# Delta net: a new order of a turn's work, its first and last turns rebuilt, and attention scores contracted over 128 rows

### What does this kernel compute?

```python
# layer 0: 8 heads of 64
scores = einsum('znqhd,znkhd->znhqk', qb, kk) * (HEAD_DIM ** -0.5)
...
# layer 1: 8 heads of 128, h = RMSNorm(x), 520 tokens
z = h @ w_in                                  # 1024 x (3*1024 q,k,v + 1024 gate + 8 b + 8 a)
qkv, new_conv = _short_conv(qkv, conv_hist, w_conv)        # 4 taps, then silu
q = _l2norm(q) * (GDN_DK ** -0.5); k = _l2norm(k)
beta = jax.nn.sigmoid(b_raw)
g = -jnp.exp(a_log) * jax.nn.softplus(a_raw + dt_bias)
...
gc = jnp.cumsum(chunks(g), axis=-1)
tinv = triangular_solve(eye + strict(kb @ k.T * decay), eye)
u = tinv @ vb; w = tinv @ (kb * jnp.exp(gc)[..., None])
def step(s, xs):                              # one chunk after the other
    v_new = ui - wi @ s
    o = qd @ s + ai @ v_new
    s = s * gl[..., None, None] + jnp.einsum('bhck,bhcv->bhkv', kd, v_new)
    return s, o
...
o = o * lax.rsqrt(jnp.mean(o * o, axis=-1, keepdims=True) + RMS_EPS) * norm_w * silu(gate)
y = o @ w_out
```

### Which lines change?

- Attention: q of the even head keeps its 64 rows in its tile with zeros in the other 64, and q of the odd head goes to a tile of its own with zeros in the first 64. Scores contract over all 128 rows of k's tile. The decode q is turned back by two small products, one of each tile.
- Before the first turn: beta is made on ScalarE as exp(-ln(1 + exp(-b))) where VectorE had an addition and a reciprocal. The scalings of the first two weight products and the conversion of the third weight tile come between or ahead of the gate rows' steps; the fourth weight tile is asked for ahead of the store and spread of the gate rows. The turning of the gate rows to columns stands at the end of turn 0.
- Turn 0 runs the third weight tile's product whole, ahead of the turning; turn 1 runs a whole product (six sixths) first. The last turn spreads sixths 14 to 19 around the sums of squares.
- Every turn: other orders on VectorE (kn, qn earlier, taps split two and two around the inversion levels, decode rows ahead of qg, kb and kbg), on ScalarE (squares of k and q at the end of the turn before, first level ahead of a tap), and on TensorE (a level ahead of chunk 3's output).
- The decay of the decode state, one multiplication of 128x1024 on GpSimd, becomes eight of 128x128 on ScalarE.

```diff
-            "act": ["wab_hi", "exp_b", "exp_sp", "ln_sp", "exp_a"],
-            "dve": ["wab_lo", "ab", "beta1", "beta", "dt", "abs", "sp", "nega", "g", "cum",
+            "act": ["wab_hi", "exp_a", "exp_b", "ln_b", "exp_sp", "ln_sp", "beta"],
+            "dve": ["wab_lo", "nega", "ab", "dt", "abs", "sp", "g", "cum",
...
                 load_c(n0 + 2)
+                if it == 0:
+                    load_c(n0 + 3)
                 if g_on:
                     if it == 0:
                         sp.wait_ge(pre["dve"].sem, pre["dve"].at("cum"))
+                        sp.wait_ge(pre["act"].sem, pre["act"].at("beta"))
                         sp.dma_start(scratch[:], rows[0:64]).then_inc(rows_out_done, 16)
                         sp.wait_ge(rows_out_done, 16)
-                        sp.wait_ge(pre["dve"].sem, pre["dve"].all())
+                        sp.wait_ge(pre["pe"].sem, pre["pe"].at("chist1"))
                     spread_rows(it)
                 if a_on:
                     sp.wait_ge(ga["act"].sem, ga["act"].at("z_v", ha))
                     sp.dma_start(o["conv_prompt"][0, 0].rearrange("i (r h m) -> h i r m", r=3, m=P)[ha], z_rows[0:3]).then_inc(zr_stored, 16)
                     sp.dma_start(o["conv_sample"][0, :, CONV - 2].rearrange("b (r h m) -> h b r m", r=3, m=P)[ha], z_rows[3:11]).then_inc(zr_stored, 16)
-                load_c(n0 + 3)
+                if it:
+                    load_c(n0 + 3)
...
-                rows_h = slice(HD * (h % 2), HD * (h % 2) + HD)
+                q = q_odd[:, h // 2 % 2] if h % 2 else zT[:, qkv_slot(h // 2, 0)]
...
-                    aux[:, b % 2, 0:(b + 1) * P], zT[rows_h, qkv_slot(h // 2, 0), b * P:(b + 1) * P],
-                    zT[rows_h, qkv_slot(h // 2, 1), 0:(b + 1) * P], start=True, stop=True))
+                    aux[:, b % 2, 0:(b + 1) * P], q[:, b * P:(b + 1) * P], zT[:, qkv_slot(h // 2, 1), 0:(b + 1) * P], start=True, stop=True))
...
-                    for r in range(3):
+                    nc.tensor.matmul(acc[0:NS, 3, 0:HD], zT[:, qkv_slot(p, 0), SEQ:T], ident[:, 0:HD], start=True, stop=True)
+                    nc.tensor.matmul(acc[0:NS, 3, HD:P], q_odd[:, p % 2, SEQ:T], ident[:, HD:P], start=True, stop=True)
+                    for r in (1, 2):
...
-            pe.wait_ge(pre["dve"].sem, pre["dve"].at("cum"))
-            for c in range(QB):
-                tr = nc.tensor.transpose(aux[:, 2, c * 64:(c + 1) * 64], rows[0:64, c * P:(c + 1) * P], ident[0:64, 0:64])
-            R.done("rows_turned", tr)
-            pe.wait_ge(pre["dve"].sem, pre["dve"].at("tokcols"))
...
+                done = set()
+                if it == 0:
+                    tail_rows(G, it, "q", n0, 0)
+                    for j in range(12, 18):
+                        weights_product(j)
+                    tail_rows(G, it, "k", n0 + 1, 1)
+                    pe.wait_ge(pre["dve"].sem, pre["dve"].at("cum"))
+                    pe.wait_ge(pre["act"].sem, pre["act"].at("beta"))
+                    for c in range(QB):
+                        tr = nc.tensor.transpose(aux[:, 2, c * 64:(c + 1) * 64], rows[0:64, c * P:(c + 1) * P], ident[0:64, 0:64])
+                    R.done("rows_turned", tr)
+                    return
+                if it == 1:
+                    for j in range(6):
+                        weights_product(j)
+                        done.add(j)
                 weights_product(0)
...
+                level_p(2)
                 chunk_o(3)
-                level_p(2)
...
+                if not a_on:
+                    for j in (14, 15):
+                        weights_product(j)
                 out_sums()
-                weights_product(14)
+                if a_on:
+                    weights_product(14)
                 level_t(4)
                 if g_on:
                     tail_rows(G, it, "k", n0 + 1, 1)
-                weights_product(15)
+                if a_on:
+                    weights_product(15)
+                else:
+                    for j in (16, 17, 18, 19):
+                        weights_product(j)
                 level_p(5)
                 outer()
                 level_t(5)
-                weights_product(16)
-                if a_on:
+                if a_on:
+                    weights_product(16)
...
+            convert(N_IN_C + 2, 0, N_IN_C // 2 + 1)
+            act.wait_ge(acol_in, 32)
+            R.done("exp_a", nc.scalar.activation(acol[32:40, 2:3], acol[32:40, 0:1], ACT.Exp))
             act.wait_ge(pre_dve.sem, pre_dve.at("ab"))
             R.done("exp_b", nc.scalar.activation(abt[0:8, 0], ab[0:8], ACT.Exp, scale=-1.0))
+            act.wait_ge(R.sem, R.at("exp_b"))
+            R.done("ln_b", nc.scalar.activation(abt[0:8, 0], abt[0:8, 0], ACT.Ln, bias=one_col[0:8]))
             act.wait_ge(pre_dve.sem, pre_dve.at("abs"))
             R.done("exp_sp", nc.scalar.activation(abt[32:40, 1], abt[32:40, 1], ACT.Exp))
             act.wait_ge(R.sem, R.at("exp_sp"))
             R.done("ln_sp", nc.scalar.activation(abt[32:40, 1], abt[32:40, 1], ACT.Ln, bias=one_col[32:40]))
-            R.done("exp_a", nc.scalar.activation(acol[32:40, 2:3], acol[32:40, 0:1], ACT.Exp))
+            act.wait_ge(pre["pool"].sem, pre["pool"].at("rows_zero"))
+            act.wait_ge(R.sem, R.at("ln_b"))
+            R.done("beta", nc.scalar.activation(rows[0:8], abt[0:8, 0], ACT.Exp, scale=-1.0))
...
+            def decayed(hb):
+
+                act.wait_ge(s_read, 16 * hb + 16)
+                act.wait_ge(gb["pe"].sem, gb["pe"].at("dx", hb))
+                for b in range(NS):
+                    B.done(f"s_dec{b}", nc.scalar.activation(s_in[:, b], s_in[:, b], ACT.Copy, scale=sm[:, 5, b:b + 1]))
...
-                    wait(gg["act"], "silu_k", ha)
-                    A.done("sq_k", nc.scalar.activation(sqg[:, 1], y[:, 1], ACT.Square))
                     act.wait_ge(spread_in[ha % 2], 32 * (ha // 2) + 32)
                     if ha:
                         wait(ga["dve"], "keep_c", ha - 1)
                     A.done("egb", nc.scalar.activation(egb[:], gcb[:, ha % 2], ACT.Exp))
+                v_new(0)
+                if a_on:
+                    factor("k", 1)
                     if b_on:
                         wait(ga["pe"], "turn_v", hb)
                         wait(ga["dve"], "dvb", hb)
                     last_tap(A, "v", 2, ha, n0 - 1)
-                    factor("k", 1)
-                v_new(0)
                 if it >= 1:
                     convert_c(n0 + 1)
                 if a_on:
@@ -1439,16 +1478,17 @@
                     A.done("edk", nc.scalar.activation(edk[:], edk[:], ACT.Exp))
                 v_new(1)
                 if a_on:
-                    A.done("sq_q", nc.scalar.activation(sqg[:, 0], y[:, 0], ACT.Square))
                     rows_out(A, "v", 2, ha, n0 - 1)
+                v_new(2)
+                if a_on:
                     factor("q", 0)
-                v_new(2)
-                convert_c(n0 + 2)
+                if it:
+                    convert_c(n0 + 2)
+                level(1)
...
+                    decayed(hb)
...
+                    for name, r in (("k", 1), ("q", 0)):
+                        wait(G, f"silu_{name}", it)
+                        G.done(f"sq_{name}", nc.scalar.activation(sqg[:, r], y[:, r], ACT.Square))
...
+                if n % 3 == 0 and n < 12:
+                    even, odd = slice(0, HD), slice(HD, P)
+                    bank = accv(in_a_bank(n))
+                    dve.wait_ge(acc_full, n + 1)
+                    A.done(f"q_even{n // 3}", nc.vector.tensor_tensor(halves(zT[even, in_a_slot(n)]), bank[even], halves(rstd[even]), ALU.mult))
+                    nc.vector.tensor_tensor(halves(q_odd[odd, n // 3 % 2]), bank[odd], halves(rstd[odd]), ALU.mult).then_inc(acc_read, 1)
+                else:
+                    scaled(zT[:, in_a_slot(n)], n, in_a_bank(n))
+
+            dve.wait_ge(up["pe"].sem, up["pe"].all())
+            A.done("q_zero0", nc.vector.memset(zT[HD:P, qkv_slot(0, 0)], 0.0))
+            A.done("q_zero1", nc.vector.memset(zT[HD:P, qkv_slot(1, 0)], 0.0))
+            A.done("q_zero2", nc.vector.memset(q_odd[0:HD], 0.0))
...
+            own(ppool, "zc")
+            scaled(zc[:, 0, CONV - 1:], N_IN_C, 0)
+            own(pact, "exp_a")
+            R.done("nega", nc.vector.tensor_scalar(acol[32:40, 3:4], acol[32:40, 2:3], -1.0, None, ALU.mult))
             own(ppe, "ab")
             R.done("ab", nc.vector.tensor_tensor(halves(ab[0:64]), aux[0:64, 2:4, 0:TH], halves(rstd[0:64]), ALU.mult))
 
-            own(pact, "exp_b")
-            R.done("beta1", nc.vector.tensor_scalar(abt[0:8, 0], abt[0:8, 0], 1.0, None, ALU.add))
-            own(R, "beta1")
-            own(ppool, "rows_zero")
-            R.done("beta", nc.vector.reciprocal(rows[0:8], abt[0:8, 0]))
-
-            dve.wait_ge(acol_in, 32)
+            own(R, "ab")
```

(106 more changed lines are left out.)

30 lines of the change are left out of this document (14 added, 16 removed).

### Where does the old version spend its time?

One profiled execution on the slowest core, in us unless ns is written; L12 is line 12 of the kernel. 1 busy time (PEld: TensorE's weight loads), 2 busy tenths in 40 slices (PEclk: granted clock), 3 DMA queues, 4 the chain that ended last, 5 costly groups with the idle time before them and its releaser, 6 DMA issues.

```text
span 1616.9 us, 29010 instructions
## 1 busy us (share of the span) xinstructions
PE 1508.2 (93%) x11780; PEld 1450.7 (90%) x11780; DVE 819.8 (51%) x1238; ACT 530.3 (33%) x839; POOL 136.0 (8%) x130
## 2 busy tenths in 40 slices
PE   6999999999999999969888888988999999999997
PEld 5788889999999999968778787888899999999997
DVE  5455555444344345576666656566544443443443
ACT  4222223322222123444424442443434222221224
POOL 3000242100000000210101010010020000000002
PEclk8899999999999999989989989999999999999999
DMA  6333413653454322232212221212223332333222
GB/s 175 76 90 88 118 52 105 193 196 97 162 169 148 95 82 75 68 86 64 67 29 81 67 67 29 81 53 57 78 79 91 90 97 85 92 90 95 87 78 92
DMA packets 242709, 150.57 MB, mean 93 GB/s; under 512 B 5116, under 2 KB 238225, under 8 KB 242340
## 3 DMA queue, kind: packets, MB, share of 16 engines
q1 hardware_dynamic: 240992, 145.06, 30.8%
q0 software_dynamic: 1312, 4.26, 0.9%
q10 hardware_dynamic: 332, 0.24, 0.1%
HBM read 140.20 MB, written 26.50 MB: 103 GB/s over the span
## 4 chain that ended last, share of the span: by engine, by line
PE 82%; DVE 9%; ACT 3%; issue 3%; DMA 1%; SPq 0%; ACTq 0%; POOL 0%; DVEq 0%
PE acc L665 49%; PE acc L926 8%; PE acc L726 5%; PE aux L1024 5%; DVE w_lo L1589 1%; PE aux L760 1%; PE aux L784 1%; PE aux L1010 1%; PE aux L1005 1%; PE aux L1085 1%; PE aux L1093 1%; PE aux L1070 1%; DVE qg L2034 1%; ACT w_hi L1212 1%; DVE kbg L2035 1%
## 5 line engine op out<-in xcount | busy, mean ns | idle before, releaser
L1589 DVE TENSOR_TENSOR w_lo<-w_raw,w_hi 128x1024 fp32r<-128x1024 f32 x200 | 256.3, 1282 | 135.2 <-ACT w_hi L1212 129.8
L1212 ACT ACTIVATE w_hi<-w_raw 128x1024 fp32r<-128x1024 f32 x200 | 209.7, 1049 | 180.3 <-PE acc L665 148.4
L665 PE MATMUL acc<-h_hi,w_hi 128*128 128x260 f32 x1456 | 191.7, 283 | 5.0 <-ACT h_hi L1224 4.2
L665 PE MATMUL acc<-h_lo,w_hi 128*128 128x260 f32 x1456 | 191.6, 284 | 0.7 <-DVE h_lo L1596 0.7
L665 PE MATMUL acc<-h_hi,w_lo 128*128 128x260 f32 x1456 | 189.6, 283 | 0.0
L665 PEld LDWEIGHTS acc<-h_hi,w_hi 128*128 128x128 f32 x1456 | 181.4, 189 | 6.7 <-ACT h_hi L1224 5.4
L665 PEld LDWEIGHTS acc<-h_lo,w_hi 128*128 128x128 f32 x1456 | 182.3, 190 | 1.5 <-DVE h_lo L1596 1.5
L665 PEld LDWEIGHTS acc<-h_hi,w_lo 128*128 128x128 f32 x1456 | 181.1, 189 | 0.0
L665 PE MATMUL acc<-g_hi,w_hi 128*128 128x260 f32 x896 | 119.1, 283 | 9.1 <-ACT g_hi L1251 5.2
L2152 POOL TENSOR_TENSOR ssum<-ssum,sq 128x520 f32<-128x520 f32 x40 | 56.2, 1406 | 840.4 <-issue 726.8
L665 PEld LDWEIGHTS acc<-g_hi,w_hi 128*128 128x128 f32 x896 | 111.6, 188 | 11.5 <-ACT g_hi L1251 6.4
(11 more groups left out here) (318 smaller groups left out, 2109.5 us busy)
## 6 DMA issues: line engine op xcount, KB each, us to landing
w_raw<-in_w_ffn_gate SPq DMA_DIRECT2D x44, 512.0 KB, 3.9
w_raw<-in_w_ffn_up SPq DMA_DIRECT2D x44, 512.0 KB, 3.8
w_raw<-in_w_ffn_down SPq DMA_DIRECT2D x32, 512.0 KB, 4.2
w_raw<-in_w_in_c SPq DMA_DIRECT2D x32, 512.0 KB, 4.2
w_raw<-in_w_in_a SPq DMA_DIRECT2D x16, 512.0 KB, 4.1
w_raw<-in_w_ffn_down SPq DMA_DIRECT2D x16, 384.0 KB, 3.4
w_raw<-in_w_out_a SPq DMA_DIRECT2D x8, 512.0 KB, 4.0
s_in<-in_state_gdn SPq DMA_DIRECT2D x8, 512.0 KB, 4.2
```

The lines of the kernel that those rows point to most:

```text
L665: last = nc.tensor.matmul(acc[:, 2 * pair + b, 0:TH], w[:, slot, k * P:(k + 1) * P], x[:, k, b * TH:(b + 1) * TH], start=part == 0 and k == 0,
L1212: nc.scalar.activation(w_hi[:, slot], w_raw[:, slot], ACT.Copy).then_inc(w_hi_made, 1)
L1589: nc.vector.tensor_tensor(w_lo[:, slot], w_raw[:, slot], w_hi[:, slot].bitcast(F32), ALU.subtract).then_inc(w_lo_made, 1)
```

### What were the times without the change?

| | |
|---|---|
| median of 3 runs | 1623.27 us (1617.62 to 1629.69) |
| profiled execution, time | 1618.9 us |
| profiled execution, span | 1616.9 us |
| TensorE matmuls busy | 1508.2 us, 93% |
| VectorE busy | 819.8 us, 51% |
| ScalarE busy | 530.3 us, 33% |
| GpSimd busy | 136.0 us, 8% |
| granted TensorE clock, mean | 0.964 |
| chain that ended last | TensorE 82%, VectorE 9%, ScalarE 3%, issue 3% |

### What was expected?

TensorE was taken to bound the kernel, with its idle time and low-clock time to be won. The terms 11 + 7 + 7 + 5 + 2 + 1 = 33 us gave 1590 us, range 1568 to 1611.

### Did it help?

New time over old: 0.9563, so faster.

The changed kernel takes 1553.23 us (median of 8 runs, 1550.1 to 1554.51) against 1623.67 us: ratio 0.9563, 95% interval 0.9546 to 0.958, 70 us less. The forecast was 1590 us within 1568 to 1611, so the direction is right and the size too small: 33 us were forecast and 70 measured, outside the range. The profiled execution spans 1549.1 us against 1616.9; TensorE's matmuls were busy 1480.4 us (96%), the mean granted clock was 0.973.

What follows compares the result with a forecast made beforehand.

Steps and rivals of the forecast that it cites:

- 7 for the decode rows: Steady turns: out-sums waited 9.6 us for the decode rows; placing these ahead of the gate products on VectorE wins 7 us.
- 7 at the inversion levels: Inversion levels waited 18.6 us for VectorE, 11.0 for ScalarE; split taps and earlier kn, qn products win 7 us.
- 5 of clock: Delta net's h_lo matmuls took 318 ns against 284 in the feed-forward part; less idle time wins back 5 us.
- Moving the state's decay from GpSimd to ScalarE is off the path: Decode state's decay: its move to ScalarE was called off the path and given no time in the sum.
- may keep the clock up a little: Attention: scores over 128 rows with a zeroed half take the same columns; 1 us net, the least certain term.
- The first turn: Two whole weight products fill TensorE's idle stretch: about 9 us of idle and 2 us of low clock, 11 us.
- the two whole weight products cover, taken as 27 us: First turn: 96 matmuls of about 0.28 us each, some 27 us, put into the stretch where TensorE idled.
- The 2 us of clock: First turn: about 2 us of low clock go, as part of its 11 us.
- The last turn: Last turn of the delta net: its rearranged pieces win 2 us.

### Why the forecast had the direction and not the size

- **The steady turns are the main term: forecast 19 us (7 for the decode rows, 7 at the inversion levels, 5 of clock), measured 48.2 us over seven turns (376.2 to 328.0).** The step that failed is the pricing by the three largest waits in the list, each cut by a part. TensorE's idle time there fell by 32 us, and its waits say where: the decode rows' 9.6 us went whole, the levels' 28.9 us (for VectorE's sums and ScalarE's copies together) became 14.6, and 8.4 us of waits for ScalarE's chunk copies (4.7 and 3.7 us in the list), which were not in the sum at all, went whole. Busy time fell by another 16.4 us for the same 2401 matmuls, at a granted clock of 0.95 for 0.93; about half of it goes with the clock (the weight loads took 8.4 us less), and the rest was not priced.

- **The main cause that the runs show is ScalarE's queue order: 21 of the 48 us.** With the squares of k and q again inside the turn, the copies of chunks 0 and 2 behind other work and level 1's copy behind the q tap, and all else new, the kernel took 1572.1 us for 1553.2, and the steady turns 348.8 us for 327.9. Undoing the level 1 move alone gave 1554.9 us and 330.7 us in the steady turns, so some 18 of the 21 us are the start of the turn, where the copy that chunk 0's products need went from 2.60 to 0.59 us behind the start of egb's exponential.

- **The two moves to which the forecast gave 7 us, the decode rows' new place and the decay on ScalarE, are worth nothing as a pair.** Added alone to the kernel before they measured 1621.5 us, ratio 0.9999 [0.9976, 1.0023]. Both taken out of the changed kernel, the steady turns took 328.0 us for 327.9 and the kernel 1555.0 us for 1553.2. So all of the 48 us comes from the other moves. Each of the two has a large effect by itself, and they cancel, as the next two points say.

- **That the decode rows ahead of the three gate products win 7 us was wrong in sign for this kernel.** With the three products put back ahead of level 3 and of the decode rows, and nothing else, the kernel took 1526.3 us, 27 us less (20 us by the traces). The wait for the decode rows was cured in either order (9.6 us before, none in the changed kernel, 2.8 us with the products back). But behind level 3 the products hold up the k tap's input, the fourth level's copy queues behind that tap on ScalarE, and TensorE waited 17.1 us for such copies; with the products back it waited 0.7 us. The forecast took the wait it saw as removed and did not ask what the moved work would now stand in front of.

- **"Moving the state's decay from GpSimd to ScalarE is off the path" was wrong where the products stand beside it.** VectorE's products qg and kb took 1.57 and 1.50 us with GpSimd's decay and mask product beside them and 0.69 us without. In the 1526.3 us kernel, bringing GpSimd's work back there cost 29 us (1555.0 us; 22 us by the traces, 19.6 of them in the steady turns). In the changed kernel's order the decay falls beside no such product, and bringing it alone back to GpSimd cost 5 us (1558.4 us), 0.9 us of it in the steady turns. The Trainium skill, page "SBUF — State Buffer", section "Who interferes with whom", says that a VectorE instruction with two SBUF inputs contends with a GpSimd instruction that reads SBUF. By that rule this trace agrees: qg and kb have two such inputs and took 0.8 to 0.9 us longer.

- **What is left of the 48 us.** ScalarE's order measured 21. The moves around the levels (levels ahead of conversions, taps two and two, level 2 ahead of chunk 3's output) measured 2 us in the steady turns undone alone, within the noise of the kernel's time, and 6 us where the fourth level did not wait (9.5 us of the kernel's time). The rest, 20 to 25 us, was not isolated: VectorE's kn and qn earlier are the one large move not undone by itself, and single moves hide one another, so their prices do not add up to the whole. Which part belongs to which stays open.

- **The attention was forecast at 1 us, "may keep the clock up a little"; measured 8.5 us ahead of the delta net, by another mechanism.** The columns were the same, as said, and the h_lo products stayed at 333 ns. But behind a product over 64 rows the next weights were loaded only when it was all but over, where behind one over 128 rows the load ran beside it. With the scores over 64 rows again and all else new, the kernel took 1568.6 us, 15 us more; from a score's second record to the next matmul went 0.40 us before, 0.41 us in that run and 0.10 us in the changed kernel. The gain is 8.5 us and not 15 because the change also adds work: with the zeroed halves and the two small products of the decode q kept, but the scores over 64 rows, this stretch took 191.9 us, against 187.6 in the kernel before. The Trainium skill, page "TensorE: Matmul & The Clock Gate", section "LDWEIGHTS (loading the stationary operand)", states that a load's time goes by its columns, not its rows; by that rule the trace agrees for the load itself (0.19 us either way), and the cost sat in what it overlapped.

- **The first turn was forecast at 11 us and gave 4.8.** The mis-sized step is the time that the two whole weight products cover, taken as 27 us. It multiplied 96 matmuls by the 0.28 us of one record, but the records overlap. In the changed kernel the second of the two products ran from 687.21 to 693.06 us, 5.85 us, and the first took as long, so the two cover 11.7 us:

```profile
687.21 2.19 PE L933 MATMUL acc<-h_hi,w_hi 128*128 128x260 f32 x16
...
693.06 1.04 PE L1007 MATMUL aux<-sqg,const 128*128 128x260 f32 x4
696.79 1.16 PE L1012 MATMUL aux<-kn 128*128 128x128 f32 x8 [2.69 <-DVE kn L2034]
```

They filled the dead stretch, whose three waits (3.1, 3.4 and 3.9 us before) shrank to one of 0.4. But the chain of squares, kn and the masked product of the keys ended after them, and TensorE stood waiting for kn (2.7 us) and for the masked product (2.8 us). In the whole first turn its idle time fell from 15.4 to 9.4 us. The 2 us of clock did not come: the granted clock was 0.93 for 0.94. This turn was read from the two traces, not tested by a run.

- **The last turn was forecast at 2 us and gave 6.3.** Idle time fell from 5.3 to 2.1 us and the clock rose from 0.93 to 1.00 (busy 40.4 to 37.5 us). Also read from the traces alone.

- **Why the range was too narrow.** 8.5 + 4.8 + 48.2 + 6.3 = 67.8 us against 33. Three terms came out too low and the first turn too high. The largest error is in the steady turns, where visible waits were trimmed to a fraction, smaller ones left out, and only 5 us taken for the 16.4 us of busy time. That the sum came no further off is in part luck: the decode rows' place, counted as a gain of 7 us, costs 20 us in the steady turns, and the largest share of the gain there came from ScalarE's order at the start of the turn, which was not in the sum.

### What carries over to other kernels?

Where an engine works through its queue in the order written, put each operation that TensorE waits for ahead of any operation that itself waits, and after moving work away from one wait read what now stands behind it: here one reorder of three 0.7 us products changed the time by 27 us. Undo a bundle's parts in pairs, since one part may give back what another wins. A GpSimd operation off the path is not free while VectorE's chain runs beside it. Take what a run of matmuls covers from the start of the first to the start of what follows, not from the mean duration times the count: here 5.85 us for 48 matmuls of 0.28 us each.

### What did the runs show of the hardware that was not expected?

- A product over 64 rows and 384 columns with 128-row products on both sides was followed by 0.54 us without a weight load; padded with zeros to 128 rows, by 0.13 us (from a score's second record to the next matmul 0.40 against 0.10 us, on the mean of 32). Filling half the array with zeros was cheaper than not using it.
- The clock can cost more than the idle time: with 4.4 and 9.3 us of idle time in 2401 matmuls the granted share was 0.98 and 0.93 and the busy time 304.0 and 318.7 us. Idle time in all does not tell the clock: with 30.8 us of it, 8.4 us in waits of at most 0.7 us, the granted share was 0.96. In the kernel before, nine of the ten falls in the steady turns came right behind a wait of 1.7 to 2.2 us; in the changed kernel five of nine came behind a wait of 2.6 to 2.7 us, and the other four behind sixteen products of 2 columns, with no idle time ahead.
- By the profile, whose GpSimd times are rough, GpSimd's decay took 1.90 us both beside VectorE's products and without them, while these took 1.5 to 1.6 us instead of 0.7. The mask product beside them stretched as well, from 1.27 to 1.73 us, so the stretch is not on VectorE's side alone.
